# Reordering the first layer norm, the boundary between two expert tables and the last two blocks of a hybrid decoder step

### What is the reference?

```python
def _layer_norm(x, g, b):
    mu = jnp.mean(xf, -1, keepdims=True)
    var = jnp.mean(jnp.square(xf - mu), -1, keepdims=True)
    return ((xf - mu) * lax.rsqrt(var + LN_EPS) * g + b).astype(x.dtype)

def _peer(x, wq, sub_keys, u_tab, v_tab):
    ...                                # queries, top 16 of 16,384 experts per head, gates gw
    pre = jnp.einsum('cd,chkd->chk', xb, u_tab[eb])
    act = jax.nn.gelu(pre, approximate=False) * gw
    return jnp.einsum('chk,chkd->cd', act, v_tab[eb])

def _layer_tail(...):
    merged = jax.nn.sigmoid(ga) * (a @ w_a_up) + jax.nn.sigmoid(gb) * (o @ w_b_up)
    h = _layer_norm(ALPHA * x + merged @ w_out, ln1_g, ln1_b)
    return _layer_norm(ALPHA * h + _peer(h, ...), ln2_g, ln2_b)
```

### Which lines change?

Four things are done.

- First norm. VectorE no longer adds the eighth chunk to the running sum; a second matmul adds it in PSUM. ScalarE takes the square root straight from PSUM, scale and epsilon included, then VectorE inverts it (before: VectorE scaled and inverted, ScalarE took the root). Scaling is one scalar-tensor-tensor instruction per chunk, all eight on VectorE (before: even chunks on GpSimd and ScalarE, odd ones on VectorE). ScalarE adds the bias while it writes `h_hi`, and eight more VectorE instructions write `h_lo`; the first query tile takes the `h_hi` passes chunk by chunk first and the `h_lo` passes afterwards. The first query weight tile is split one output tile earlier. The first group of four query tiles is unrolled.
- Table boundary. The first `v` tile and its cells are split ahead of the last `u` block's activation. GpSimd rebuilds `h` chunk by chunk, each behind four further `v` blocks.
- Last two blocks. All passes of both blocks are done for the first token tile, then for the second.
- Second norm. ScalarE sums half of the second token tile's row while VectorE sums the other half; root, scale and epsilon are one ScalarE instruction.

```diff
-            def norm_scale(src):
-                pool.wait_ge(S["ln_root"], 1)
-                for k in range(0, DC, 2):
-                    pool.tensor_tensor(src[:, k, :], src[:, k, :], ln_root, ALU.mult).then_inc(S["ln_scaled"], 1)
-
...
-            norm_scale(pre)
...
             pool.wait_ge(S["u_done"], 2 + NK)
             for k in range(DC):
+                pool.wait_ge(S["v_done"], 2 + 4 * (k + 1))
...
                         .then_inc(S["merged_hi_made"], 1)
-            for m in range(DC + 2, 2 * DC):
+            for m in range(DC + 2, 2 * DC - 1):
                 act.wait_ge(S["tiles_done"], UP_AT + m - 1)
                 up_high(0, m)
 
-            def norm(src, dst, g, b):
+            def norm(src, g, b):
                 for k in range(DC):
                     act.wait_ge(S["ln_centred"], k + 1)
                     act.activation(squares[:, k, :], src[:, k, :], ACT.Square).then_inc(S["ln_square"], 1)
-                act.wait_ge(S["ln_recip"], 1)
-                act.activation(ln_root, ln_root, ACT.Sqrt).then_inc(S["ln_root"], 1)
-                for k in range(0, DC, 2):
-                    act.wait_ge(S["ln_scaled"], k // 2 + 1)
-                    act.activation(dst[:, k, :], src[:, k, :], ACT.Identity, bias=par[:, b + k:b + k + 1],
-                                   scale=par[:, g + k:g + k + 1]).then_inc(S["ln_even"], 1)
-
-                    act.wait_ge(S["ln_even"], k // 2 + 1)
-                    act.wait_ge(S["ln_odd"], k // 2 + 1)
-                    act.activation(token_pair(h_hi, k), xt[:, k * T:(k + 2) * T].rearrange("p (c t) -> p c t", c=2), ACT.Copy)\
+                act.wait_ge(S["ln_stat"], 2)
+                act.wait_ge(S["eps_ready"], 1)
+                act.activation(ln_root, psum[:, LN_BANKS[1], 0:T], ACT.Sqrt, bias=eps[:, 0:1], scale=1.0 / D)\
+                    .then_inc(S["ln_root"], 1)
+                for k in range(DC):
+                    act.wait_ge(S["ln_scaled"], k + 1)
+                    act.activation(token_part(h_hi, k), src[:, k, :], ACT.Identity, bias=par[:, b + k:b + k + 1])\
                         .then_inc(S["h_hi_made"], 1)
 
             def wq_high(i, k):
...
-
             act.wait_ge(S["out_sample_ready"], 2)
             act.wait_ge(S["merged"], 2 + DC)
             wq_high(0, 0)
+            act.wait_ge(S["tiles_done"], OUT_AT + DC - 2)
+            up_high(0, 2 * DC - 1)
             wq_high(0, 1)
             act.wait_ge(S["params_loaded"], 16)
-            norm(pre, h, P_LN1G, P_LN1B)
+            norm(pre, P_LN1G, P_LN1B)
 
             act.sem_inc(S["q_evac"], 2)
 
...
+            def v_high(i, k):
+                raw, sem, count = expert_tile(i, k)
+                act.wait_ge(sem, count + 16 * NK // RING)
+
+                act.wait_ge(S["v_hi_used"], i * RING + k + 1)
+                act.wait_ge(S["v_lo_made"], i * RING + k + 1)
+                act.activation(halves_of(w_hi, k, D), raw, ACT.Copy).then_inc(S["v_hi_made"], 1)
 
...
+                if b == NK - 1:
+                    act.wait_ge(S["u_hi_used"], 2 + NK - 1)
+                    act.wait_ge(S["u_lo_made"], 2 - SHARED + NK - 1)
+                    v_high(0, 0)
                 act.wait_ge(S["u_done"], 2 + b + 1)
                 act.activation(raw_of(b), out[:, TP:WIDE], ACT.Copy).then_inc(S["samp_kept"], 1)
                 if known < TP:
                     act.activation(gelu_all[:, b, known:TP], out[:, known:TP], ACT.Gelu).then_inc(S["gelu_kept"], 1)
                 act.activation(out[:, 0:known], out[:, 0:known], ACT.Gelu).then_inc(S["gelu_back"], 1)
...
-
-                act.wait_ge(S["v_hi_used"], i * RING + k + 1)
-                act.wait_ge(S["v_lo_made"], i * RING + k + 1)
-                act.activation(halves_of(w_hi, k, D), raw, ACT.Copy).then_inc(S["v_hi_made"], 1)
-
-            for k in range(RING):
-                if k < 2:
-                    act.wait_ge(S["u_hi_used"], 2 + NK - 1 + k)
-                    act.wait_ge(S["u_lo_made"], 2 - SHARED + NK - 1 + k)
+            act.wait_ge(S["u_hi_used"], 2 + NK)
+            act.wait_ge(S["u_lo_made"], 2 - SHARED + NK)
+            for k in range(1, RING):
                 v_high(0, k)
             with act.Fori(1, V_OPEN // RING) as i:
                 for k in range(RING):
...
             def row_sqrt(n):
-                act.wait_ge(S["row_varied"], n + 1)
-                act.activation(row_root[:, n:n + 1], row_root[:, n:n + 1], ACT.Sqrt).then_inc(S["row_rooted"], 1)
+                act.wait_ge(S["row_square"], n + 1)
+                act.wait_ge(S["eps_ready"], 1)
+                act.activation(row_root[:, n:n + 1], row_var[:, n:n + 1], ACT.Sqrt, bias=eps[:, 0:1], scale=1.0 / D)\
+                    .then_inc(S["row_rooted"], 1)
 
             def sample_step(b):
...
             row_sqrt(1)
+            act.wait_ge(S["v_filled"], 2)
+            act.activation(junk[:, 2, 0:512], psum[:, 3, :], ACT.Copy, accum_out=row_part).then_inc(S["row_half"], 1)
+            act.wait_ge(S["row_half"], 1)
             row_squares(2, 2)
             row_sqrt(2)
...
+                if 0 < n < DC - 1:
                     dve.wait_ge(S["out_free"], 4 + n + 1)
...
-
-
+            def norm(src, g, b):
                 dve.wait_ge(S["ln_stat"], 1)
                 chain(dve.tensor_scalar(ln_mean, psum[:, LN_BANKS[0], 0:T], 1.0 / D, None, ALU.mult))
                 for k in range(DC):
                     dve.tensor_tensor(src[:, k, :], src[:, k, :], ln_mean, ALU.subtract).then_inc(S["ln_centred"], 1)
-                dve.wait_ge(S["ln_stat"], 2)
-                chain(dve.tensor_scalar(ln_root, psum[:, LN_BANKS[1], 0:T], 1.0 / D, EPS, ALU.mult, ALU.add))
-                dve.reciprocal(ln_root, ln_root).then_inc(S["ln_recip"], 1)
                 dve.wait_ge(S["ln_root"], 1)
-                for k in range(1, DC, 2):
-                    chain(dve.tensor_tensor(src[:, k, :], src[:, k, :], ln_root, ALU.mult))
-                    dve.tensor_scalar(dst[:, k, :], src[:, k, :], par[:, g + k:g + k + 1], par[:, b + k:b + k + 1],
-                                      ALU.mult, ALU.add).then_inc(S["ln_odd"], 1)
-
-            norm(pre, h, P_LN1G, P_LN1B)
-            for k in range(0, DC, 2):
-                dve.wait_ge(S["h_hi_made"], k // 2 + 1)
-                dve.tensor_tensor(token_pair(h_lo, k), xt[:, k * T:(k + 2) * T].rearrange("p (c t) -> p c t", c=2),
-                                  token_pair(h_hi, k), ALU.subtract).then_inc(S["h_lo_made"], 1)
+                dve.wait_ge(S["ln_centred"], DC)
+                chain(dve.reciprocal(ln_root, ln_root))
+                for k in range(DC):
+                    dve.scalar_tensor_tensor(src[:, k, :], src[:, k, :], par[:, g + k:g + k + 1], ln_root,
+                                             ALU.mult, ALU.mult).then_inc(S["ln_scaled"], 1)
+                for k in range(DC):
+                    dve.wait_ge(S["h_hi_made"], k + 1)
+                    dve.scalar_tensor_tensor(token_part(h_lo, k), src[:, k, :], par[:, b + k:b + k + 1], token_part(h_hi, k),
+                                             ALU.add, ALU.subtract).then_inc(S["h_lo_made"], 1)
+
+            norm(pre, P_LN1G, P_LN1B)
             low, beside = h_lo[:, TP:T], h_hi[:, T:WIDE]
-            dve.wait_ge(S["h_lo_made"], DC // 2)
+            dve.wait_ge(S["h_lo_made"], DC)
             dve.tensor_copy(bass.AP(beside.tensor, beside.offset, [list(beside.ap[0]), [PITCH, DC], [1, TS]]),
                             bass.AP(low.tensor, low.offset, [list(low.ap[0]), [PITCH, DC], [1, TS]]))\
                 .then_inc(S["h_lo_made"], 1)
...
                     slot_rows(r + 2)
+                if b == NK - 1:
+                    dve.wait_ge(S["g_applied"], 2 + ROUNDS)
+                    dve.wait_ge(S["g_filled"], ROUNDS)
+                    cells_split(0, 0)
+                    dve.wait_ge(S["u_done"], 2 + NK - 1)
+                    v_low(0, 0)
                 dve.wait_ge(S["gelu_back"], r + 1)
                 if known < TP:
                     dve.wait_ge(S["gelu_kept"], r + 1)
...
                     v_low(i, k)
 
-            for q in range(2):
-                dve.wait_ge(S["v_filled"], q + 1)
-                row_mean_of(1 + q, 2 * q)
-            row_variance(1)
+            dve.wait_ge(S["v_filled"], 1)
+            row_mean_of(1, 0)
             row_inverse(1)
             row_norm(1, 0)
-            row_variance(2)
+            dve.wait_ge(S["v_filled"], 2)
+            chain(dve.tensor_reduce(row_mean[:, 2:3], psum[:, 2, :], AX.X, ALU.add))
+            dve.wait_ge(S["row_half"], 1)
+            dve.tensor_scalar(row_mean[:, 2:3], row_mean[:, 2:3], row_part, -1.0 / D, ALU.add, ALU.mult)\
+                .then_inc(S["row_centre"], 1)
             row_inverse(2)
             dve.tensor_tensor(row_shift[:, 2:3], row_mean[:, 2:3], row_root[:, 2:3], ALU.mult).then_inc(S["row_normed"], 1)
...
 
-            pe.wait_ge(S["chunks_summed"], DC - 1)
```

(113 more changed lines are left out.)

### What did one profiled run look like?

The page is one execution under the profiler, slowest core; times in us unless marked ns, Lnnn a source line. Parts: engine busy times, 40 slices in busy tenths (PEclk is TensorE's granted clock), DMA queues, the critical chain, the costliest instruction groups (busy, mean ns, idle before and its releaser), DMA issues.

```text
span 1194.1 us, 22831 instructions
## 1 busy us (share of the span) xinstructions
PE 1134.6 (95%) x7693; PEld 1028.8 (86%) x7693; DVE 815.0 (68%) x1837; ACT 501.7 (42%) x934; POOL 421.1 (35%) x231
## 2 busy tenths in 40 slices
PE   7998897898699999999999999999999999999997
PEld 6997676587699999999999999998888888878886
DVE  4446935556699899976666777735666668657665
ACT  4334435333434444445444444443333334324433
POOL 1010225042365777695666666664000003000000
PEclk9998898989899999999999999999999999999998
DMA  6774577334134454543444334444555558545552
GB/s 236 263 268 166 159 251 263 129 105 161 54 139 142 164 188 159 193 163 137 141 141 137 132 136 141 141 144 161 192 193 193 193 192 333 169 148 194 179 192 88
DMA packets 55827, 205.41 MB, mean 172 GB/s; under 512 B 6336, under 2 KB 6336, under 8 KB 55392
## 3 DMA queue, kind: packets, MB, share of 16 engines
q1 hardware_dynamic: 48960, 177.30, 43.1%
q0 software_dynamic: 6528, 27.20, 6.8%
q10 hardware_dynamic: 288, 0.31, 0.1%
HBM read 201.41 MB, written 3.38 MB: 172 GB/s over the span
## 4 chain that ended last, share of the span: by engine, by line
PE 82%; DVE 6%; issue 5%; POOL 4%; ACT 2%; DMA 0%; POOLq 0%; DVEq 0%; ACTq 0%
PE psum L1916 29%; PE psum L1857 9%; PE psum L1847 9%; PE psum L1848 8%; PE psum L1890 5%; PE psum L1581 5%; PE psum L1585 4%; PE psum L1582 4%; POOL w_lo L596 4%; PE psum L1826 1%; PE psum L1784 1%; PE psum L1780 1%; PE psum L1781 1%; PE psum L1565 1%; DVE small L1054 1%
## 5 line engine op out<-in xcount | busy, mean ns | idle before, releaser
L596 POOL TENSOR_TENSOR w_lo<-ring,w_hi 128x1024 fp32r<-128x1024 f32 x116 | 300.7, 2599 | 143.0 <-ACT w_hi L831 143.0
L1847 PE MATMUL psum<-h_hi,w_hi 128*128 128x272 f32 x1024 | 261.7, 294 | 0.0
L1848 PE MATMUL psum<-h_lo,w_hi 128*128 128x256 f32 x1024 | 255.1, 280 | 0.0
L881 ACT ACTIVATE w_hi<-ring 128x1024 fp32r<-128x1024 f32 x128 | 135.6, 1061 | 215.5 <-PE psum L1916 211.8
L831 ACT ACTIVATE w_hi<-ring 128x1024 fp32r<-128x1024 f32 x128 | 135.6, 1060 | 204.7 <-PE psum L1848 144.1
L1847 PEld LDWEIGHTS psum<-h_hi,w_hi 128*128 128x128 f32 x1024 | 192.7, 188 | 0.3 <-issue 0.2
L1848 PEld LDWEIGHTS psum<-h_lo,w_hi 128*128 128x128 f32 x1024 | 192.8, 188 | 0.0
L1916 PE MATMUL psum<-w_hi,cells_hi 128*128 128x512 f32 x512 | 159.3, 392 | 2.7 <-ACT w_hi L881 2.7
L1440 DVE TENSOR_TENSOR w_lo<-ring,w_hi 128x1024 fp32r<-128x1024 f32 x128 | 157.1, 1227 | 2.8 <-ACT w_hi L881 2.8
L1916 PE MATMUL psum<-w_hi,cells_lo 128*128 128x512 f32 x512 | 158.6, 391 | 0.0
L1857 PE MATMUL psum<-h_hi,w_lo 128*128 128x264 f32 x1024 | 146.5, 285 | 3.0 <-POOL w_lo L596 2.8
(11 more groups left out here) (300 smaller groups left out, 1756.9 us busy)
## 6 DMA issues: line engine op xcount, KB each, us to landing
ring<-experts_u_dram SPq DMA_DIRECT2D x128, 512.0 KB, 3.2
ring<-experts_v_dram SPq DMA_DIRECT2D x128, 512.0 KB, 3.2
ring<-weights_dram SPq DMA_DIRECT2D x78, 512.0 KB, 3.2
arena<-k_cache_dram POOLq DMA_DIRECT2D x16, 576.0 KB, 6.2
arena<-v_cache_dram POOLq DMA_DIRECT2D x16, 512.0 KB, 7.9
kv_out_dram<-arena POOLq DMA_DIRECT2D x1, 2244.0 KB, 8.0
arena<-alibi_dram POOLq DMA_DIRECT2D x1, 1664.0 KB, 8.4
xt<-x_t_dram SPq DMA_DIRECT2D x2, 528.0 KB, 5.9
```

Source lines behind the costliest of these rows:

```text
L596: pool.tensor_tensor(halves_of(w_lo, k, D), raw, halves_of(w_hi, k, D), ALU.subtract)\
L881: act.activation(halves_of(w_hi, k, D), raw, ACT.Copy).then_inc(S["v_hi_made"], 1)
L1847: pe.matmul(out[:, 0:WIDE], part(hi, c, P), h_hi[:, at:at + WIDE], start=(c == 0), stop=False)
L1848: last = pe.matmul(out[:, 0:TP], part(hi, c, P), h_lo[:, at:at + TP], start=False, stop=False)
```

### How long did it take before?

| what | value |
|---|---|
| median of three executions | 1196.89 us (1194.83 to 1199.79) |
| the profiled execution, its own time | 1195.77 us |
| span of its records | 1194.1 us |
| TensorE matmul busy | 1134.6 us, 95% |
| VectorE busy | 815.0 us, 68% |
| ScalarE busy | 501.7 us, 42% |
| GpSimd busy | 421.1 us, 35% |
| mean granted TensorE clock | 0.979 |
| chain that ended last | PE 82%, DVE 6%, issue 5%, POOL 4%, ACT 2% |

### Faster or slower?

The edit saved 0.52% of the run time.

The changed kernel takes 1190.91 us (1190.12 to 1191.66) where the kernel before took 1196.38 us in the same comparison: a ratio of 0.9948, 95% interval 0.9925 to 0.9972, so it is 5.5 us (0.46%) faster by the medians and 0.52% (6.2 us) by the ratio, with 3.3 to 9.0 us inside the interval. On which side of 0.5% it lies is therefore not settled. That lies in the predicted range (1185.5 to 1194.0), 1.4 us above the predicted 1189.5.

A forecast was written before the change was run, and what follows sets the result against it. TensorE was taken to bound the kernel almost everywhere, so only its standstills could yield gains: norm 3.2, boundary 4.2, tail nothing, about 7.4 us in sum. Predicted 1189.5 us, range 1185.5 to 1194.

The forecast's parts named there:

- Boundary: Between the two tables: nearly all of a 2.70 us standstill plus 1.69 us in the first block goes; 4.2 us counted.
- Norm: First norm: first query tile ends at about 312.2 instead of 316.19, 4.0 us sooner, of which 3.2 us is counted.
- The 0.8 us: First norm: 4.0 us counted as 3.2, because TensorE, trickling through the first query tile, may stay longer at lower clock.
- Tail: Kernel's end: second token tile's transposes start as now, less what is saved above; no gain counted, within 0.5 us.
- Later stages shift along: Stages behind the gains: they shift with the sum of about 7.4 us, because TensorE sets their pace.
- the loss that the prediction feared: Second table: GpSimd's delayed rebuilding could slow VectorE's splits by a few tenths in many blocks; with held-back h_lo, 1198 us.

### Why was the prediction right, and what it had wrong?

The forecast was 7.4 us of gain, 1189.5 us; measured were 1190.91 us and 5.5 us by the medians (ratio 0.9948, interval 0.9925 to 0.9972, which is 3.3 to 9.0 us). The main cause of the measured outcome is that TensorE loses less time in two places: behind the first table it no longer stands still for 2.70 us and no longer runs a slow block behind that, and at the first norm it waits less. From the last low pass of the first expert table to the third block of the second it needs 6.46 us instead of 10.97, and from the last output tile's low pass to the copy of the first query tile 18.20 us instead of 21.61. With the boundary's part alone the kernel took 1193.9 us against 1199.23 (ratio 0.9963), and with the norm's part alone 1193.42 against 1199.23 (0.9949), so neither place carries the gain by itself.

- **Boundary, forecast 4.2 us, measured 4.51.** The size was right: 2.70 us of idle time and 1.69 us by which the first block of the second table (4.41 us) exceeded a steady one (2.72). But the prediction added them as two losses, with two remedies, and gave no cause for the slow block. The two hang together. The block's low part was ready at 820.95, 1.65 us before its low pass began, so no split held the block up; the granted clock was 1.00 during the standstill and 0.61 on average in the block. With the norm's part alone, which leaves this place as it was, the block again took 4.42 us at 0.61 behind a standstill of 2.70 us. With GpSimd's additions paced and nothing else, VectorE's splits took 0.28, 0.42 and 1.23 us instead of 0.80, 0.85 and 1.77, the standstill shrank by 0.84 us to 1.86, and the block ran at clock 1.00, 1.59 us shorter: 2.43 us in all. With the tile made ready ahead and nothing else, the standstill and the slow block both went, but the slow splits cost the next two blocks 0.77 us: 3.74 in all. Either remedy gives back the clock, which is nearly all of the 1.66 us by which they overlap (3.74 and 2.43 alone, 4.51 together). Each remedy alone was traced once.
- **Norm, forecast 3.2 us, measured 3.41 in the profiled pair.** The add of the last chunk left the path as forecast: from the last residual add's start to the mean's start 1.24 us instead of 2.49. VectorE's sixteen instructions took 6.56 us where 7.4 were forecast. From the reciprocal's start to the first query tile's end the forecast was 9.3 us (302.9 to 312.2), and 9.94 were measured, because the step after these instructions was wrong: the first query tile was said to end with the last `h_lo` chunk, TensorE trickling along, that is multiplying each chunk as it came, from the first `h_hi` chunk. TensorE did not trickle. It also waited for an increment that ScalarE gives behind its whole norm, and so started 2.90 us behind ScalarE's first chunk; VectorE had its last `h_lo` chunk at 313.94, the tile ended at 315.48. With that increment moved ahead of the norm, TensorE started 0.65 us behind the first chunk, and reciprocal to tile end took 8.84 us instead of 9.94. The 0.8 us was allowed for a clock that stays low while TensorE trickles. The clock was low (0.50 until about 314), but behind a standstill of 5.82 us and not through trickling, so that the allowance covered the late start was luck.
- **Tail, forecast nothing within 0.5 us, measured 0.44 us slower.** The reason given was the right one, though the trace rather than a run of its own shows it: VectorE sums the second token tile behind the first one's norm, 1.80 us behind the last product instead of 0.04, so the half sum saves less than its later place costs. With the old end in the changed kernel the stretch was 11.02 us instead of 12.02, and over all traces it took 11.02 to 11.58 us with the old end, 11.94 and 12.02 with the new one.
- **Later stages shift along, forecast whole.** The 499.3 us between the first query tile and the last low pass of the first table and the 356 us of the second table's stage agree to 0.1 us. So the loss that the prediction feared, VectorE's splits slowed in many blocks of the second table by GpSimd's delayed additions, did not come (0.09 us).
- **What was not in the sum: the clock ahead of the change.** In the profiled pair 2.70 us were lost before the norm, because a gate tile that the change doesn't touch ran at half clock (6.87 us instead of 3.85). The change isn't needed for it. With the instructions of the kernel before ahead of that tile it took 3.85, 5.53, 6.73 and 3.84 us in four traces; with those of the changed kernel 6.87, 6.67, 3.84 and 5.53 us. The same goes for the size of the norm's gain. The old norm's stretch took 21.61, 22.76, 24.61 and 23.91 us in four traces (mean 23.2), the new one's 18.20, 18.11 and 19.18 (mean 18.5): 4.7 us on average, since the profiled execution of the kernel before had the shortest of the four. In two of the old norm's traces the sixteen matmuls of the variance took 5.51 and 6.00 us at a granted clock near 0.50, otherwise 3.83 us at 1.00; with the new norm they took 3.83 us in all four traces. Whether the change makes this rarer or chance did, so few traces don't show. The ratio of 0.9949 that the norm's part alone measured (0.993 to 0.9967, so 4.0 to 8.4 us of 1199) agrees with 4.7 and not with 3.4.

What stays open is how much of the difference between the forecast 7.4 and the measured 5.5 us is the clock's and how much is the sample's: the kernel before ranged from 1193.37 to 1202.3 us over the comparisons, with medians of 1196.38 and 1199.23. The interval holds both numbers. That the two parts add is shown by their stretches, which are the same alone as together (6.46 us, and 18.11 against 18.20), and not by the times: by the ratios the parts brought 4.4 and 6.1 us in one comparison, 10.5 together, and the whole change 6.2 us, at most 9.0, in another.

### What carries over to other kernels?

Price a stall at a stage boundary by the whole stretch to the first steady block, not by the idle gap and the slow block as separate gains: two remedies for one stall overlap. Read the granted clock in a slow block that follows a standstill before putting the block down to a late operand: here the operand had long been ready. When work is handed on chunk by chunk, list every semaphore that the consumer waits for; one increment that the producer gives at its end undoes the chunking. Before a difference of a few microseconds between two traces is explained, cut both at common marks and look at the granted clock in stretches that the change doesn't touch.

### What did the hardware show?

VectorE's instructions on SBUF slowed beside GpSimd's additions: a cast of 128x256 from 0.28 to 0.83 us, a subtraction with two SBUF inputs from 0.42 to 0.86, one of 128x1024 from 1.23 to 1.77, while a product of one PSUM and one SBUF operand took 0.42 beside these additions too (at 817.23 in the kernel before, where GpSimd adds from 816.79 on). The Trainium skill ("SBUF — State Buffer", section "Who interferes with whom") says that an instruction with two SBUF inputs contends with a GpSimd instruction that reads SBUF, that a cast can do so, and that one with at most one SBUF input outside the modes in which VectorE uses two ports doesn't. These rows agree with it.

TensorE's granted clock differed between executions in stretches with the same instructions, and with it their time: 3.84 to 6.87 us for one gate tile, 21.61 to 24.61 us for one norm. Effects of 3 to 5 us are of that size here, and the times of single executions didn't tell them apart; stretches cut at common marks did, where TensorE's clock was the same on both sides. Behind a standstill of 2.70 us one block of the second table ran at 0.61 of full clock on average, in two traces, and cost 1.69 us more than a steady one; behind one of 1.86 us, in one trace, it ran at 1.00 and cost 0.10 us more.
